# Paired squares in the RMS norms and a rearranged opening in an eight-core decoder step

**Profile.** The page is one execution under the profiler, slowest core; times in us unless marked ns, Lnnn a source line. Parts: engine busy times, 40 slices in busy tenths (PEclk is TensorE's granted clock), DMA queues, the critical chain, the costliest instruction groups (busy, mean ns, idle before and its releaser), DMA issues.

```text
span 2034.3 us, 29924 instructions; the slowest of 8 cores (2009.4 to 2034.3 us)
## 1 busy us (share of the span) xinstructions
PE 1883.4 (93%) x10258; PEld 862.9 (42%) x10258; DVE 871.0 (43%) x1510; ACT 698.2 (34%) x1096; POOL 172.0 (8%) x363
## 2 busy tenths in 40 slices
PE   4899999999999899998989997899999888899997
PEld 1444444344434233343434443445454532454553
DVE  2565533344335853433656562232222367422224
ACT  2544433322236742123354443221012466210122
POOL 0011110000000000100001111000010000010000
PEclk9999999999999999999999998999999988899999
DMA  8333546797875158878646443544243230143342
GB/s 188 71 67 77 91 78 127 191 223 158 208 195 108 32 104 218 198 193 222 144 116 119 93 82 72 119 69 71 52 76 65 44 62 1 32 81 71 52 68 94
DMA packets 122067, 220.29 MB, mean 108 GB/s; under 512 B 45600, under 2 KB 48544, under 8 KB 118816
## 3 DMA queue, kind: packets, MB, share of 16 engines
q0 software_dynamic: 35952, 114.08, 33.8%
q1 hardware_dynamic: 85968, 104.30, 17.2%
HBM read 277.10 MB, written 48.89 MB: 160 GB/s over the span
## 4 chain that ended last, share of the span: by engine, by line
PE 70%; DMA 11%; DVE 9%; issue 4%; ACT 4%; SPq 1%; DVEq 0%; POOL 0%; ACTq 0%; POOLq 0%
PE ps L576 70%; DMA S_2_109<-st_in 2%; DVE rt L604 2%; DMA uT_64<-g_73 2%; DMA S_3_110<-st_in 2%; DMA x_62<-xTp 1%; ACT sq L592 1%; DMA S_0_107<-st_in 1%; DMA wr<-wa 1%; DMA S_1_108<-st_in 1%; DVE rec_129 L607 1%; ACT rec_128 L592 1%; DMA x_63<-xTp 1%; DVE rec_128 L607 1%; DMA x_131<-xTp 1%
## 5 line engine op out<-in xcount | busy, mean ns | idle before, releaser
L576 PE MATMUL ps<-h_44,wr 128*128 128x512 bf16 x1824 | 416.8, 384 | 11.7 <-DVE h_44 L607 7.1
L576 PE MATMUL ps<-h_45,wr 128*128 128x512 bf16 x1824 | 416.7, 382 | 5.1 <-DVE h_45 L607 2.5
L576 PEld LDWEIGHTS ps<-h_44,wr 128*128 128x128 bf16 x1824 | 176.0, 99 | 229.4 <-issue 33.0
L576 PEld LDWEIGHTS ps<-h_45,wr 128*128 128x128 bf16 x1824 | 174.4, 98 | 225.4 <-issue 29.1
L256 POOL DMA_DIRECT2D wr<-w x152 | 80.6, 531 | 1069.2 <-PE ps L576 942.4
L576 PE MATMUL ps<-aT_103,wr 128*128 128x512 bf16 x704 | 161.6, 383 | 0.9 <-DVE aT_136 L604 0.7
L576 PE MATMUL ps<-aT_105,wr 128*128 128x512 bf16 x704 | 159.8, 379 | 0.0
L592 ACT ACTIVATE s_104<-ps 128x512 f32<-128x512 f32 x88 | 52.2, 595 | 299.8 <-PE ps L576 277.7
L604 DVE TENSOR_TENSOR aT_103<-s_104,ps 128x512 bf16<-128x512 f32 x88 | 60.3, 687 | 221.3 <-PE ps L576 177.6
L604 DVE TENSOR_TENSOR aT_105<-s_106,ps 128x512 bf16<-128x512 f32 x88 | 60.4, 688 | 212.8 <-PE ps L576 184.7
L576 PE MATMUL ps<-wr,h_44 128*128 128x512 bf16 (+1 forms) x576 | 128.5, 371 | 4.2 <-ACT rstd_58 L592 1.9
(11 more groups left out here) (288 smaller groups left out, 2155.4 us busy)
## 6 DMA issues: line engine op xcount, KB each, us to landing
wr<-w POOLq DMA_DIRECT2D x88, 512.0 KB, 6.8
wr<-wa POOLq DMA_DIRECT2D x24, 1024.0 KB, 10.8
wr<-w POOLq DMA_DIRECT2D x64, 352.0 KB, 7.0
wr<-wo POOLq DMA_DIRECT2D x16, 512.0 KB, 7.8
S_0_107<-st_in SPq DMA_DIRECT2D x16, 512.0 KB, 6.6
S_1_108<-st_in SPq DMA_DIRECT2D x16, 512.0 KB, 7.2
S_2_109<-st_in SPq DMA_DIRECT2D x16, 512.0 KB, 6.8
S_3_110<-st_in SPq DMA_DIRECT2D x16, 512.0 KB, 6.9
```

Source lines behind the costliest of these rows:

```text
L576: self.S.op("pe", lambda e: e.matmul(out, lhsT, rhs, start=start, stop=stop, skip_group_check=skip), r, w, dur=k * max(0.1, self.n(out) * ...
```

**Old kernel.**

| | before |
|---|---|
| time, median of 3 runs (lowest, highest) | 2084.12 us (2041.24, 2163.0) |
| profiled execution: time | 2035.38 us |
| its span on the slowest core; all cores | 2034.3 us; 2009.4 to 2034.3 us |
| mean granted TensorE clock, by core | 0.976 to 0.981 |
| TensorE matmuls busy | 1883.4 us, 93% of the span |
| VectorE busy | 871.0 us, 43% |
| ScalarE busy | 698.2 us, 34% |
| TensorE busy in the span's first 20 us, then 20 to 60 us | 3.97 us, then 26.4 us |
| TensorE waits put down to ScalarE's squares | 46.9 us in 36 waits, the longest 15.9 us |

**Computes.**

```
def rms_norm(x, g):
    xf = x.astype(jnp.float32)
    y = xf * lax.rsqrt(jnp.mean(xf * xf, axis=-1, keepdims=True) + RMS_EPS)
    return (y * g.astype(jnp.float32)).astype(x.dtype)

def swiglu(x, w1, w3, w2):
    return (jax.nn.silu(x @ w1) * (x @ w3)) @ w2
...
    for layer in range(DEPTH):
        hp = rms_norm(xp, norm_mix[layer])
        hs = rms_norm(xs, norm_mix[layer])
        ...             # retention (layer 0) or windowed attention (layer 1)
        xp = xp + yp
        xs = xs + ys
        xp = xp + swiglu(rms_norm(xp, norm_ffn[layer]), ffn_w1[layer], ffn_w3[layer], ffn_w2[layer])
        xs = xs + swiglu(rms_norm(xs, norm_ffn[layer]), ffn_w1[layer], ffn_w3[layer], ffn_w2[layer])
    y_prompt = rms_norm(xp, norm_final)
    y_sample = rms_norm(xs, norm_final)
```

**Modification.** The blocks 0 and 1, 2 and 3, 4 and 5 of a norm are squared as before, then each pair is added on VectorE in bf16, and the sum goes through one matmul of ones; blocks 6 and 7 go alone. So a norm has 5 matmuls of ones in place of 8, and 3 additions. In the opening, the weight loads wait for the second quarter of the first x tile; the loads of the second x tile and its rotation tables are issued ahead of the fourth weight unit, which waits for that x tile; the norms of the second tile and the sample tile and the computation of the sinks are queued later; the first head's q and k projections for the first tile run ahead of its v projections. The estimate by which streams are interleaved for the q and k pieces now includes when h will be ready (`t_h`).

```diff
@@ -224,9 +224,10 @@
         self.placed = []
         self.gate = {}
 
-    def start(self, gate):
+    def start(self, gate, hook):
 
         self.gate = gate
+        self.hook = hook
         if not self.collect:
             self.fill()
 
@@ -253,6 +254,8 @@
             self.cur[key] = ent
             self.head = a + n
             dst = self.tile[:, a:a + n]
+            if self.next in self.hook:
+                self.hook.pop(self.next)()
             self.S.op("pool", (lambda o_, i_: (lambda e: e.dma_start(out=o_, in_=i_)))(dst, src), self.gate.get(self.next, ()), [b],
                       dsem=f"w{self.next % self.NSEM}", nbytes=n * 256)
             self.next += 1
@@ -665,7 +668,7 @@
 
         j = Ctx()
         j.cx, j.gi, j.pool, j.to_x, j.after = cx, gi, pool, to_x, after
-        j.sq, j.mm, j.nmm, j.out, j.bk = [], [], 0, None, None
+        j.sq, j.mm, j.nmm, j.out, j.bk, j.half = [], [], 0, None, None, None
         self.jobs.append(j)
         cx.job = j
         return j
@@ -684,18 +687,31 @@
         self.sqi += 1
         cx = j.cx
         self.act(self.sq[:, s, :cx.NT], cx.x[:, kc, :cx.NT], AF.Square, [cx.xb[kc]], [self.sqb[s]])
-        j.mm.append(s)
-        self.sqown[s] = j
+        if j.half is not None:
+            a = j.half
+            j.half = None
+            NT = cx.NT
+            self.tt(self.sq[:, a, :NT], self.sq[:, a, :NT], self.sq[:, s, :NT], ALU.add, [self.sqb[a], self.sqb[s]], [self.sqb[a]])
+            j.mm.append((a, 2))
+        else:
+            self.sqown[s] = j
+            if kc % 2 == 0 and kc < KC - 2:
+                j.half = s
+            else:
+                j.mm.append((s, 1))
 
     def norm_do_mm(self, j):
         if j.bk is None:
             pool = j.pool if any(i not in self.held for i in j.pool) else (0, 1, 2, 3)
             j.bk, j.bb, j.hold = self.pb(pool, True)
-        s = j.mm.pop(0)
+        if not j.mm:
+            j.mm.append((j.half, 1))
+            j.half = None
+        s, wt = j.mm.pop(0)
         del self.sqown[s]
         NT = j.cx.NT
-        self.mm(j.bk[:, :NT], self.cb[:, CB_ONES:CB_ONES + 128], self.sq[:, s, :NT], j.nmm == 0, j.nmm == KC - 1, [self.sqb[s], self.cbb], [j.bb])
-        j.nmm += 1
+        self.mm(j.bk[:, :NT], self.cb[:, CB_ONES:CB_ONES + 128], self.sq[:, s, :NT], j.nmm == 0, j.nmm + wt == KC, [self.sqb[s], self.cbb], [j.bb])
+        j.nmm += wt
         if j.nmm == KC:
             self.nrstd += 1
             j.rstd_ap, (j.rstd_buf,) = self.rstd[self.nrstd % 2]
@@ -730,7 +746,7 @@
             for _ in range(4):
                 if j.sq and self.S.t_read(j.cx.xb[j.sq[0]]) <= t + 0.5:
                     self.norm_do_sq(j)
-            while j.mm and self.S.t_read(self.sqb[j.mm[0]]) <= t:
+            while j.mm and self.S.t_read(self.sqb[j.mm[0][0]]) <= t:
                 self.norm_do_mm(j)
 
     def norm_now(self, cx):
@@ -738,7 +754,7 @@
         j = getattr(cx, "job", None)
         if j is None:
             return
-        assert j.out or j.nmm + len(j.mm) + len(j.sq) == KC
+        assert j.out or j.nmm + sum(w for _, w in j.mm) + (j.half is not None) + len(j.sq) == KC
         while not j.out:
             if j.sq:
                 self.norm_do_sq(j)
@@ -747,6 +763,15 @@
             if j.mm:
                 self.norm_do_mm(j)
         self.norm_do_out(j, KC)
+
+    def t_h(self, cx):
+
+        j = getattr(cx, "job", None)
+        if j is None:
+            return self.S.t_read(cx.hb[0])
+        if j.out:
+            return self.S.t_read(j.rstd_buf) + 0.8
+        return max(self.S.t_read(b) for b in cx.xb) + 3.5 + 0.25 * len(j.sq)
 
     def h_of(self, cx):
         self.norm_now(cx)
@@ -902,7 +927,7 @@
         load_sin(0)
         load_sin(1)
 
-        def P(h, ti):
+        def P(h, ti, lead=False):
             cx = cxs[ti]
             p = (h * 2 + ti) % 2
             rp, (rpb,) = self.rope[ti]
@@ -937,7 +962,8 @@
                         self.X.later(1, second)
                         if which == 1 and last and scx is None:
                             self.ring.done(("qk", h))
-                return (8, fn, self.need(cx.hb[:1], pool=DN))
+                nd = self.need(pool=DN)
+                return (8, fn, lambda: max(nd(), self.t_h(cx)))
 
             def vg(kind, c):
                 def fn():
@@ -1016,8 +1042,12 @@
             for which in range(2):
                 for half in range(2):
                     pcs.append(qk_half(which, half))
-                for c in range(2):
-                    pcs.append(vg("v", which * 2 + c))
+                if not lead:
+                    for c in range(2):
+                        pcs.append(vg("v", which * 2 + c))
+            if lead:
+                for c in range(4):
+                    pcs.append(vg("v", c))
             if last and scx is not None:
                 pcs.append((8, r_qk, self.need(pool=DN)))
             if last and scx is not None:
@@ -1169,7 +1199,7 @@
         X = self.X
         first_norms()
         first_state(0, 0)
-        X.run(P(0, 0))
+        X.run(P(0, 0, s == 0))
         uT.append(M.tile("uT1", [128, 16, TT], BF16, self.xoff[idle], 16))
         uT_bufs(1)
         late = []
@@ -1699,11 +1729,17 @@
         yout = DR["yTp"].rearrange("(kc p) t -> p kc t", p=128)
         xbuf_of = [0, 1, 2, 0]
 
-        def load_x(t, parts=2, after=()):
+        def place_x(t):
             c = T[t]
             i = xbuf_of[t]
             c.x, c.xb = M.tile(f"x{i}", [128, KC, TT], F32, self.xoff[i], KC)
             c.h, c.hb = self.h[t % 2]
+
+        def load_x(t, parts=2, after=(), placed=False):
+            c = T[t]
+            i = xbuf_of[t]
+            if not placed:
+                place_x(t)
             n = KC // parts
             for k in range(parts):
                 self.dma("sp", c.x[:, k * n:k * n + n, :], xin[:, k * n:k * n + n, t * TT:(t + 1) * TT], after,
@@ -1713,25 +1749,34 @@
             r, rb = self.rope[t % 2]
             self.dma("sp", r[:, :, :], DR["rope"][:, :, t * TT:(t + 1) * TT].rearrange("c p t -> p c t"), [], rb, f"rope{t % 2}")
 
+        self.S.op("act", lambda e: e.preload_act_table_set("natural_log_exp_and_others"), (), (), dur=1.3)
+        self.S.table = "natural_log_exp_and_others"
         self.dma("pool", self.cb[:, :], DR["cb"][:, :], (), [self.cbb], "c1")
         load_x(0, 4)
         self.dma("sp", self.sp[:, :], DR["spar"][:, :], (), [self.spb], "c0")
+        self.dma("sp", self.cf[:, :], DR["cf32"][:, :], (), [self.cfb], "c2")
         load_rope(0)
-        self.dma("sp", self.cf[:, :], DR["cf32"][:, :], (), [self.cfb], "c2")
-        self.ring.start({0: T[0].xb})
-        first = [] if self.ring.collect else [self.ring.cur[("v", 0)][2]]
-        load_x(1, 2, first)
-        load_rope(1)
+        place_x(1)
+
+        def rest():
+            load_x(1, 2, [self.ring.cur[("v", 0)][2]], True)
+            load_rope(1)
+        self.ring.start({0: T[0].xb[2:4], 3: T[1].xb}, {3: rest})
+        if self.ring.collect:
+            load_x(1, 2, [], True)
+            load_rope(1)
         self.dma("sp", self.xs[:, :, :], DR["xTs"].rearrange("(kc p) t -> p kc t", p=128), [], self.xsb, "xs")
         self.dma("sp", self.ropes[0][:, :, :], DR["rope"][:, :, SEQ:SEQ + NS].rearrange("c p t -> p c t"), [], self.ropes[1], "ropes")
-
-        es, esb, esr, esrb = self.es, self.esb, self.esr, self.esrb
-        self.act(es[:, 0, :], self.sp[:, SP_SINK:SP_SINK + 16], AF.Exp, [self.spb], [esb])
-        self.vcopy(esr[:, :], es[:, 0, :], [esb], [esrb])
-        self.vcopy(es[:, 1, :], esr[:, :], [esrb], [esb])
-        self.tt(es[:, 2, :], es[:, 0, :], es[:, 1, :], ALU.subtract, [esb], [esb])
-        self.tt(es[:, 2, :], es[:, 2, :], es[:, 1, :], ALU.subtract, [esb], [esb])
-        self.stt(esr[:, :], es[:, 2, :], self.cf[:, CF_P1:CF_P1 + 1], es[:, 1, :], ALU.mult, ALU.add, [esb, self.cfb], [esrb])
+        def sinks():
+
+            es, esb, esr, esrb = self.es, self.esb, self.esr, self.esrb
+            self.act(es[:, 0, :], self.sp[:, SP_SINK:SP_SINK + 16], AF.Exp, [self.spb], [esb])
+            self.vcopy(esr[:, :], es[:, 0, :], [esb], [esrb])
+            self.vcopy(es[:, 1, :], esr[:, :], [esrb], [esb])
+            self.tt(es[:, 2, :], es[:, 0, :], es[:, 1, :], ALU.subtract, [esb], [esb])
+            self.tt(es[:, 2, :], es[:, 2, :], es[:, 1, :], ALU.subtract, [esb], [esb])
+            self.stt(esr[:, :], es[:, 2, :], self.cf[:, CF_P1:CF_P1 + 1], es[:, 1, :], ALU.mult, ALU.add, [esb, self.cfb], [esrb])
+
         NBK = (2, 3)
         allp = [(h, j, gp) for h in range(RH) for j in range(4) for gp in range(2)]
         for s in range(2):
@@ -1741,8 +1786,9 @@
                 def first():
                     self.norm(ta, 0, NBK)
                     self.norm_now(ta)
-                    self.norm(tb, 0, NBK)
-                    X.later(4, lambda: self.norm(scx, 0, NBK))
+                    X.later(9, lambda: self.norm(tb, 0, NBK))
```

(2 more changed lines are left out.)

**Outcome.** Change in run time: -0.63%.

The change made the kernel 0.63% faster: ratio to the kernel before 0.9937, 95% interval 0.9908 to 0.9966. On 2040 us that is 13 us (7 to 19), half of the forecast 25 us. The median of the changed kernel's runs was 2029.38 us (2027.7 to 2075.92), that of before, measured beside it, 2063.12 us (2041.24 to 2163.0). Some runs of either kernel had one die at a lower clock; the ratio leaves them out, which is why it is smaller than the step between the medians.

The account below looks back on a forecast made before the run. The prediction took TensorE to bound nearly the whole kernel, busy 1883.4 of 2034.3 us. It took 19 us for the norms' matmuls and 6 us for the opening off 2035.4 us, predicting 2012 us, range 1994 to 2046.

Parts of the forecast that it names:

- the price of one matmul: In the norms: a matmul removed among other matmuls saves close to its duration; 75 of 200 are worth 25.6 us.
- three quarters: Norms at the opening, end and stage joints keep their length, so 19 us of the 25.6 us were counted.
- The rival of the forecast: In the norms: additions queue behind VectorE's evictions, each norm ends 1.5 us later, time stays about 2045 us; no chance given.
- the 75 additions: In the norms, on VectorE: at most 0.67 us each, and VectorE has room for them.
- The opening was to give 6 us: Opening: earlier weights, q and k before v, and an earlier second x tile together give about 6 us.
- the second x tile earlier: Opening: without the fourth weight unit beside it, the tile comes microseconds earlier, taking most of a 3.60 us wait.
- starting them one quarter of x earlier: Opening: the first projection waits for weights landing late; issuing them earlier gives about 2 us.
- contention with the rest of x: Opening: the earlier weight loads compete with the remaining x loads; some cost set against the 2 us, no size given.
- Running q and k first: Opening, first projections: putting q and k ahead of v hides the 1.57 us wait for v.
- The interleaving estimate: Interleaving of streams: better ordering from the readiness estimate was counted as nothing.
- The likeliest class, within 2%: Whole kernel: a time within 2% of before, given 0.66, against 0.28 for faster and 0.06 for slower.

**Why the direction was right and the size wrong.**

The kernel became 0.63% faster (ratio 0.9937, 0.9908 to 0.9966), 13 us where 25 us were forecast.

**The main cause of the gain** is the 75 matmuls that disappear. With the pairs alone in the old kernel, the ratio to the old kernel was 0.9959 (0.9924 to 0.9994); with the new opening and interleaving alone it was 1.0008 (0.998 to 1.0036). Leaving the matmuls out with no additions and nothing else changed gave 0.9921 (0.989 to 0.9952).

**The step that failed** is the price of one matmul. The forecast said that a matmul that disappears is worth close to its duration, 25.6 us for 75 of 200, of which it counted three quarters, 19 us. It isn't, because matmuls overlap: a row's mean of 371 ns is the time from one matmul's start to its own end, and the next starts long before that. The profile showed it all along: 16 matmuls of 128x512 took 3.61 us together, so 15 of them came (3.61 - 0.38) / 15 = 0.215 us apart, at a granted clock of 1.0 (2.4 GHz). Narrow ones, 32 in 1.95 us, came 0.054 us apart. (Wide are the matmuls of 512 columns, narrow those of 128.) It holds for the whole trace: on core 1 no two neighbouring 512-column matmuls, of 7099 pairs, start less than 0.215 us apart, and from one of the norm's own to the next start it is 0.216 us in the median. 60 wide and 15 narrow ones make 60 x 0.215 + 15 x 0.054 = 13.7 us. The busy time of the whole engine, in which overlaps count once, fell by 10.8 us in the changed kernel (1879.5 to 1868.7 us, mean of the cores whose trace has every matmul), by 11.3 us in the run that only left matmuls out and by 13.6 us with the pairs alone, while the busy time of the norm's own group fell by some 25 us in the first two. A group's busy time is a sound price only for matmuls that stand alone.

The Trainium skill, "TensorE: Matmul & The Clock Gate", section "Single matmul latency", gives (398 + N) / 2.4 ns at the high clock, 379 ns for 512 columns, and a gap of N / 2.4 + 2.5 ns between isolated matmuls in a row, 216 ns (section "Back-to-back issue gap"). The traces agree with both: 0.38 us for one, 0.215 us apart. The same section's 131 ns for a sustained stream is not borne out here, where the shortest distance is 0.215 us.

**How much of the 13.7 us reached the end** can be told only roughly. The median over the runs of the mean core span fell from 2026.8 us by 11.2 us with the matmuls left out, 12.7 us with the whole change and additions of one column, 8.1 us with the pairs alone and 8.9 us with the whole change; the kernel before alone scatters by 9 us between runs. The slowest core's time fell by 16 us (10 to 22) with the matmuls left out and 8 us (1 to 15) with the pairs. The forecast counted only three quarters, because at the joints between stages a norm's matmuls run in gaps that the squares set. The waits agree with that: 31 us behind squares, the first wait left out, before, and 25.0 us behind the additions and 4.1 us behind the squares after. No run isolates it. A second piece goes with the clock: the median of the mean granted clock was 0.9786 before, and 0.9761, 0.9762 and 0.9761 in the changed kernel, with the pairs alone and with the matmuls left out; 0.0025 of some 2020 us is 5 us, an estimate. It fell when nothing but matmuls was left out, and it didn't with the new opening alone (0.9792); why it falls is open.

**VectorE took a small part of the rest.** The rival of the forecast was that the additions pile up behind evictions and eat the whole gain. They took 0.42 us each, not the 0.67 us of the forecast. The whole change had a median mean span of 2017.9 us, and 2014.1 us with each addition cut to one column (ratio to the kernel before 0.9915, 0.9884 to 0.9946, in place of 0.9937); the pairs alone had 2018.7 us, and 2015.6 us with the matmuls simply left out. Both differences point to 3 to 4 us for the 75 additions, which the forecast put at nothing; with this scatter neither is exact.

**The opening was to give 6 us** (weights earlier, q and k before v, the second x tile earlier) **and gave nothing**: the new opening and interleaving alone had a ratio of 1.0008. The traces show three reasons.

- The weights landed hardly earlier. The forecast read rightly that the first projection had waited for the weights and not for h, and booked about 2 us for starting them one quarter of x earlier; by the change it is two quarters. They were issued 5.6 us earlier (14.8 to 9.2 us, mean of the 8 cores), with half of x, the constants and the rotation table still under way, and the first unit then took 14.4 us in place of 9.3. It landed 0.4 us earlier, and the first projection started 0.4 us earlier. On the two slowest cores, which are different ones, the difference looks like 3 us (26.25 to 23.24 us).
- The same start caught a load behind it. The rotation table, issued at about 5 us, took 23 to 30 us to land, by core, in place of 10.5 to 12.6. On the slowest core the first q and k results sat in their four PSUM banks until 32.85 us, and TensorE waited 3.84 us (2.7 us on average over the cores). The forecast named contention with the rest of x and forgot the table. Running q and k first, booked as a gain of 1.57 us, fills all four banks and so leaves TensorE nothing else to do; that this order is at fault is read from the program and the waits, and no run took it back alone. Loading the table ahead of the last half of x made it worse: the wait for the table was gone, but the last quarter of x was usable only at 27.58 us, the 37 KB that hold the norm's gains landed at 33.6 us, and the first projection started at 34.58 us.
- The norms were queued later. The second x tile was whole at 42.67 us on the slowest core, but its squares started at 46.9 us on average over the cores, where before they had started at 47.3 us. With only the norms of the second tile and the sample tile put back to their early places, TensorE took 38.0 us from the 64th to the 200th projection's weight load in place of 41.0 us (before: 41.8 us), and the 200th was loaded at 81.0 us in place of 84.4 us (before: 83.0 us). The forecast did not price the later norms at all.

Whether the 3.4 us that the early norms give back in the opening last to the end is not shown: the spans of four runs scatter by more. The interleaving estimate was never run by itself, so what it does is open; all that is shown is that it and the new opening together bring nothing measurable.

The likeliest class, within 2%, came out, and 2029 us lies in the range. That is no credit to the working: the forecast gain of 1.2% lay in that class too, and the amount was half of what was argued.

**What to carry to other kernels.**

Price a matmul that you remove from a dense stream by the distance between starts (length of a run of equal matmuls divided by their number), not by its mean duration or its group's busy time. When a bulk transfer is started earlier, ask first whether it lands earlier (here 5.6 us of start gave 0.4 us of landing), then list every small load that will still be under way and what waits for it. Compare the mean over all cores, not the slowest core of one run with that of another. An earlier arrival is worth nothing if the code that uses it is queued later in the same change.

**What the runs showed of the hardware.**

- **Small loads land late beside casting bulk loads.** A 512 KB table issued by SyncE at about 5 us landed in 11 us when the weight units (1 MB each once cast) of GpSimd's queue were issued from 15 us, and in 27.5 us on core 1 when they were issued from 9.8 us; with the table ahead of half of x, 37 KB of constants took 28.8 us. It isn't always so: with the early norms, whose first loads are the same, the table took 24 to 30 us on six cores, 18.4 and 12.9 us on the other two. The bulk load pays as well: the first weight unit took 14.4 us in place of 9.3. The DMA list of the changed kernel, first 60 us of core 1 (queue: packets, MB, share; then KB and us to landing):

```profile
q0 software_dynamic: 720, 4.49, 43.8%
q1 hardware_dynamic: 4288, 6.11, 36.5%
...
rope_53<-rope SPq DMA_DIRECT2D x1, 512.0 KB, 27.5
```

A packet of the weight queue moves 4.49 MB / 720 = 6.2 KB, one of the other queue 1.4 KB. The Trainium skill, "DMA: Bandwidth & Descriptors", section "SWDGE vs HWDGE vs iDMA", says that each engine goes round-robin between its queues; turns of unequal size would fit the late landing, but no run here tells whether that is the reason.

- **A lower mean clock with less work.** The kernels with 75 matmuls fewer ran at a mean granted clock of 0.9758 to 0.9777 (medians over their runs), the kernel before at 0.9786 and the new opening with all its matmuls at 0.9792. Nothing here tells why.
